# Three loads of the tail moved ahead, from the merge stage to the mLSTM stage

### Which function is being tuned?

```python
h = rmsnorm(x, norm_mix_pre)
z = h @ w_in                      # aq ak av mq mk mv mo gates ga gm
a_out = axial_gqa(aq, ak, av, q_norm, k_norm) @ w_attn_o
m_out = bidir_mlstm(mq, mk, mv, mo, gate_pre, b_if, mlstm_norm) @ w_mlstm_o
merged = sigmoid(ga) * a_out + sigmoid(gm) * m_out
x = x + rmsnorm(merged @ w_out, norm_mix_post)
h = rmsnorm(x, norm_ffn_pre)
u = h @ w_up
gate = dwconv_centred(u[..., :D_FF], conv_w, conv_b)
y = (gelu(gate) * u[..., D_FF:]) @ w_down
return x + rmsnorm(y, norm_ffn_post)
```

### Which lines change?

The first gain and the core's own rows are loaded in the loop over the heads, at the last head, behind its neg_tri and a wait for the last far sum (summed, 12); own rows first. The second gain is loaded behind the wait for m_weighed at the loop's end. The three waits for branches are gone, and load_gain is defined ahead of the loop.

```diff
+            def load_gain(i, name, done):
+                pool.dma_start(tail_gain[0:QT, i, :], small[name].partition_broadcast(QT)).then_inc(done, 16)
+
             for n in range(MH):
 
                 after(pool, decayed, n)
@@
                                        negA[:, d * MH + n:d * MH + n + 1, :].to_broadcast([P, 2, OWN]),
                                        ALU.add).then_inc(logs_made, 1)
+                if n == MH - 1:
+
+                    pool.wait_ge(summed, 2 * NFAR)
+                    pool.dma_start(x_own[0:QT, :, :], x_rows.rearrange("(t p) d -> p t d", p=QT)).then_inc(tail_in, 16)
+                    load_gain(0, "norm_mix_post", tail_in)
 
                 after(pool, m_weighed, n)
@@
             pool.wait_ge(m_weighed, MH)
 
-            def load_gain(i, name, done):
-                pool.dma_start(tail_gain[0:QT, i, :], small[name].partition_broadcast(QT)).then_inc(done, 16)
-
-            pool.wait_ge(branches, 3)
-            load_gain(0, "norm_mix_post", tail_in)
-            pool.wait_ge(branches, 4)
-            pool.dma_start(x_own[0:QT, :, :], x_rows.rearrange("(t p) d -> p t d", p=QT)).then_inc(tail_in, 16)
-            pool.wait_ge(branches, 5)
             load_gain(1, "norm_ffn_pre", tail_in)
```

### What does the profiler show before the change?

The page is one execution under the profiler, slowest core; times in us unless marked ns, Lnnn a source line. Parts: engine busy times, 40 slices in busy tenths (PEclk is TensorE's granted clock), DMA queues, the critical chain, the costliest instruction groups (busy, mean ns, idle before and its releaser), DMA issues.

```text
span 540.7 us, 8444 instructions; the slowest of 8 cores (530.1 to 540.7 us)
## 1 busy us (share of the span) xinstructions
PE 497.8 (92%) x3138; PEld 446.2 (83%) x3138; DVE 390.2 (72%) x710; ACT 299.8 (55%) x542; POOL 52.2 (10%) x74
## 2 busy tenths in 40 slices
PE   3799778999999999999998987969999999999995
PEld 3797758899999888988897976749998889988893
DVE  3777996999952426656778856686877877788775
ACT  6747768766634325343645635556655555556552
POOL 0004310000242000312012110020000000000000
PEclk9899979999999999999989997987999999999999
DMA  6654143222150004000423497635666666677742
GB/s 173 211 194 137 60 139 111 79 78 77 52 173 1 1 0 157 2 0 1 155 79 118 128 244 220 220 117 160 204 204 205 212 209 215 200 205 215 212 143 64
DMA packets 22472, 72.69 MB, mean 134 GB/s; under 512 B 3759, under 2 KB 4023, under 8 KB 22432
## 3 DMA queue, kind: packets, MB, share of 16 engines
q1 hardware_dynamic: 21568, 69.17, 41.2%
q0 software_dynamic: 864, 2.99, 2.0%
HBM read 71.29 MB, written 0.86 MB: 133 GB/s over the span
## 4 chain that ended last, share of the span: by engine, by line
PE 77%; DVE 7%; DMA 7%; ACT 3%; issue 2%; POOL 1%; SPq 0%; DVEq 0%; POOLq 0%; ACTq 0%
PE ps L213 17%; PE ps L205 14%; PE ps L207 13%; PE ps L206 13%; PE ps L214 8%; DMA w_raw<-in_weights 4%; DMA x_in_t<-in_x_t 3%; PE ps L1900 3%; DVE w_lo L1119 2%; PE ps L1888 2%; PE ps L1879 2%; PE ps L1902 1%; PE ps L1880 1%; ACT w_hi L686 1%; PE ps L1989 1%
## 5 line engine op out<-in xcount | busy, mean ns | idle before, releaser
L1119 DVE TENSOR_TENSOR w_lo<-w_raw,w_hi 128x1024 fp32r<-128x1024 f32 (+3 forms) x125 | 147.3, 1181 | 58.6 <-ACT w_hi L686 57.9
L213 PE MATMUL ps<-h,w_hi 128*128 128x416 f32 x512 | 159.5, 372 | 4.2 <-issue 1.8
L686 ACT ACTIVATE w_hi<-w_raw 128x1024 fp32r<-128x1024 f32 (+3 forms) x125 | 127.4, 1022 | 42.0 <-DMA w_raw<-in_weights 27.0
L214 PE MATMUL ps<-h,w_lo 128*128 128x208 f32 x512 | 133.3, 260 | 0.0
L213 PEld LDWEIGHTS ps<-h,w_hi 128*128 128x128 f32 x512 | 97.5, 190 | 8.5 <-issue 5.1
L214 PEld LDWEIGHTS ps<-h,w_lo 128*128 128x128 f32 x512 | 99.1, 194 | 1.2
L205 PE MATMUL ps<-w_hi,h 128*128 128x512 f32 (+3 forms) x208 | 75.0, 361 | 11.4 <-DVE w_lo L1119 7.9
L207 PE MATMUL ps<-w_lo,h 128*128 128x512 f32 (+3 forms) x208 | 74.0, 356 | 0.0
L206 PE MATMUL ps<-w_hi,h 128*128 128x512 f32 (+3 forms) x208 | 73.9, 356 | 0.0
L205 PEld LDWEIGHTS ps<-w_hi,h 128*128 128x128 f32 (+1 forms) x208 | 41.2, 198 | 16.9 <-issue 9.0
L207 PEld LDWEIGHTS ps<-w_lo,h 128*128 128x128 f32 (+1 forms) x208 | 41.1, 198 | 5.4
(11 more groups left out here) (258 smaller groups left out, 981.8 us busy)
## 6 DMA issues: line engine op xcount, KB each, us to landing
w_raw<-in_weights SPq DMA_DIRECT2D x114, 512.0 KB, 4.5
x_in_t<-in_x_t SPq DMA_DIRECT2D x7, 512.0 KB, 6.3
w_raw<-in_weights SPq DMA_DIRECT2D x8, 256.0 KB, 3.7
negA<-negA_scratch POOLq DMA_DIRECT2D x1, 832.0 KB, 4.9
x_own<-in_x_rows POOLq DMA_DIRECT2D x1, 832.0 KB, 10.7
out_y<-y_n SPq DMA_DIRECT2D x4, 208.0 KB
w_raw<-in_weights SPq DMA_DIRECT2D x2, 408.0 KB, 8.9
x_in_t<-in_x_t SPq DMA_DIRECT2D x2, 256.0 KB, 4.9
```

Source lines behind the costliest of these rows:

```text
L213: pe.matmul(out, w_hi, x, start=first, stop=False, skip_group_check=True)
L214: return pe.matmul(out[:, 0, :], w_lo, x[:, 0, :], start=False, stop=last, skip_group_check=True)
L686: act.activation(w_hi[:, c % RING, 0:width(c)], raw[:, c % RAW, 0:width(c)], ACT.Copy).then_inc(w_hi_done, 1)
L1119: dve.tensor_tensor(w_lo[:, c % RING, 0:n], raw[:, c % RAW, 0:n], w_hi[:, c % RING, 0:n].bitcast(F32), ALU.subtract).then_inc(w_split, 1)
```

### How long did it take before?

| | us |
|---|---|
| median of three runs | 540.65 |
| the three runs | 541.89, 537.27, 540.65 |
| the profiled execution | 542.87 |
| its span, core 0 (the slowest) | 540.7 |
| spans of the other cores | 530.1 to 534.8 |
| TensorE busy, core 0 | 497.8 |
| VectorE busy, core 0 | 390.2 |

### Faster or slower?

The kernel now needs 1.1% less time.

The changed kernel takes 533.99 us, the median of four runs (532.23 to 534.86), against 540.32 of the kernel before in the same sessions (four runs, 537.27 to 541.89): a ratio of 0.9894, 95% interval 0.9852 to 0.9935. It is 6.3 us faster. The profiled execution took 534.86 us around a span of 532.7.

What follows compares the result with a forecast made beforehand. TensorE, 92% busy, was taken to bound the kernel, stalling in the merge stage on late weights. Terms -7.8 + 1.0 + 0.4 = -6.4 us took the median 540.65 to 534.3 us, range 531.0 to 540.0.

Steps and rivals of the forecast that it cites:

- The loads cause the stall: Merge stage: three GpSimd loads in flight make weight chunks land about 3 to 4 us late, and TensorE waits for them.
- The term of -7.8: Merge stage: stall taken away, 5.4 us of TensorE gaps before w_lo plus 2.4 us of slow clock; bounds 0 and 8.5.
- the prediction's mark: Sign of being right: fourth branch's end to TensorE's end before the tail's norms takes 35 to 36 us, not 43.
- The term of +1.0 for the ring: Merge stage: three raw weight buffers, 6.8 us a round against TensorE's 6.55, give back 1.0 us; bounds 0 and 4.7.
- The term of +0.4 for the new place: Last far sum, about 267 us: x_own overlaps a weight transfer in flight by at most 0.6 us, costing 0.4; bounds 0 and 5.5.
- the cover named in the prediction: ScalarE after the last far sum: next chunk converted at 270.05, next work due at 276.31, 4 us of room.
- the prediction had 1.7 to 2.3: Sign of being right: TensorE's waits at 270 us stay at 1.7 to 2.3 us.
- have longer still: Chunks behind the next one at the new place: ScalarE converts nothing between 270.05 and 276.31, so they have more room.
- The sum: Whole kernel: -7.8 + 1.0 + 0.4 = -6.4 us, giving 534.3 against the median, 536.5 for the profiled execution.
- The ring taking over: Rival, merge stage: chunks land in 5.5 us under load, not 4.5, so 4.7 us is given back: 538.0; chance 0.18.
- the loads not being the cause: Rival, merge stage: all eight cores fetch weights at once, so the stall stays: 540.7; chance 0.12.
- a price of several us at the new place: Rival, last far sum: a weight chunk 5.5 us late plus slow clock costs 7.9 us: 541.8; chance 0.08.

Runs made afterwards that it cites:

- experiment 1: Changed kernel without the three loads, GpSimd filling x_own and the two gains with constants; 531.53 us, ratio 0.9877 to the kernel before.
- experiment 2: Kernel before with the core's own rows loaded a second time at the old place (832 KB more, into x1); 542.56 us, ratio 1.0068.
- experiment 6: Kernel before with the same three loads issued by SyncE in its queue of weights, at about the old times; 538.52 us, ratio 0.9989.
- experiment 3: Changed kernel with only the own rows early, both gains back behind the third and fifth branch; 533.92 us, ratio 0.9914 to the kernel before.
- experiment 11: Changed kernel with the own rows back in the merge stage in two 416 KB halves behind branches 3 and 5, gains early; 534.42 us, ratio 0.9911.
- experiment 10: The changed kernel itself measured once more beside the kernel before; 531.30 us, ratio 0.9858.
- experiment 7: Changed kernel with the second and third gain (832 KB) also loaded at the new place; 533.84 us, ratio 0.9900 to the kernel before.
- experiment 8: Changed kernel with 832 KB of doubled loads at the new place (half the own rows into x1, the third gain); 534.51 us, ratio 0.9912.
- experiment 9: Kernel before with the own rows in four 208 KB pieces behind branches 1 to 4, gains behind 5 and 6; 537.33 us, ratio 0.9963.
- experiment 5: Changed kernel with all three loads in a row right behind the last root of the mLSTM stage; 539.06 us, ratio 1.0005 to the kernel before.
- experiment 4: Changed kernel with only the gains early, the own rows back behind the fourth branch; 537.57 us, ratio 0.9977 to the kernel before.

### Why the prediction came out, point by point

- **The loads cause the stall: shown.** Taking them out of the kernel gives a stage 4.1 us shorter, doubling one 4.4 us longer, and the queue doesn't matter (experiments 1, 2, 6).
- **The term of -7.8.** Between the two slowest cores it holds and is even a little short: 8.0 us at the x1 row, and from the fourth branch's end to TensorE's end before the tail's norms 34.7 us (313.06 to 347.75) where it was 43.3; the prediction's mark was 35 to 36. But core 0 was the hardest hit of eight, with gaps of 5.4 where the mean is 4.0; by the mean core the losses were 4.0 + 2.2 = 6.2 us, the stage became 5.2 and the span 5.5 shorter (533.2 to 527.6). Core 0 before and core 6 after took head 3's norm at about 299 us, all other cores at 291.0 to 295.7; which core comes late differs from run to run. So the slowest core need not be the one with the largest stall, and for the median the term was probably 1 to 2 us too large. That is argued: in experiments 3 and 11 the slowest core wasn't the latest one but the one with the longest stage (54.3 us).
- **The term of +1.0 for the ring: mis-sized.** It measured nothing. The landings do pace the ring: ScalarE waits for 15 of the 21 chunks that it converts from 301 us on, by 0.2 to 1.6 us. Rows of its timeline after:

```profile
311.98 1.06 ACT L686 ACTIVATE w_hi<-w_raw 128x1024 fp32r<-128x1024 f32 x1 [1.20 <-DMA w_raw<-in_weights]
...
317.98 1.06 ACT L686 ACTIVATE w_hi<-w_raw 128x1024 fp32r<-128x1024 f32 x1 [0.76 <-DMA w_raw<-in_weights]
...
321.79 1.06 ACT L686 ACTIVATE w_hi<-w_raw 128x1024 fp32r<-128x1024 f32 x1 [1.17 <-DMA w_raw<-in_weights]
```

  But TensorE has no gap. The landings shown above are 4.74, 4.12, 3.84, 3.76 and 4.93, mean 4.28 us and not 4.5, so a round is 4.28 + 2.31 = 6.6 us against 6.55, and the margin that I called nothing to spare is kept on all eight cores (gaps 0 to 0.5 us). The mistake was to charge 1.0 us for a margin of which my own working said that it holds, from a median that had the slow landings in it.
- **The term of +0.4 for the new place: about nothing.** The overlap is there, as predicted. The weights' transfer in flight and what hangs on it, after:

```profile
264.53 5.48 DMA w_raw<-in_weights
270.03 1.07 ACT w_hi L686
```
```profile
272.65 1.06 ACT L686 ACTIVATE w_hi<-w_raw 128x1024 fp32r<-128x1024 f32 x1 [0.89 <-DMA w_raw<-in_weights]
276.34 0.60 ACT L963 ACTIVATE m_raw<-ps 104x516 f32<-104x516 f32 x1 [2.63 <-PE ps L1991]
```
```profile
272.90 0.34 PE L205 MATMUL ps<-mq_hi,mk_hi 128*128 128x208 f32 x1 [1.19 <-DVE state L1448]
```

  x_own is issued 0.7 us before the transfer lands (0.6 predicted), and that one takes 5.48 us where it took 6.01. The next chunk is late by 0.89 us, and ScalarE then still has 2.63 us to wait for TensorE: the cover named in the prediction. Core 6's last far sum comes 2.2 us later than core 0's did, so the positions are shifted by that. TensorE waits 1.19 us and not 1.73; the prediction had 1.7 to 2.3. The larger delay came behind that: the prediction priced only the transfer in flight, and what x_own and the gain did to the next ones (9.9 us each) it covered with the words that they "have longer still". They had, with 1.9 us to spare.
- **The sum.** -6.4 predicted, -6.3 measured between the medians, where the interval allows 3.5 to 8.0; measured again it was 0.9858, or -7.7 (experiment 10), and the profiled executions lie 8.0 apart (542.87 and 534.86, for a forecast of 536.5). So agreement within 0.1 us is luck. By the mean core two errors cancel: some 1.5 us too much taken away, and 1.4 us added for two costs that measured about nothing. By the two slowest cores only the second error is there, and the forecast fell 1.6 us short.
- **The rivals.** The ring taking over, the loads not being the cause and a price of several us at the new place are all refuted: no landing of a weight chunk in core 6's merge stage over 5 us, a stage as short as without loads, and 50.4 us for the mLSTM stretch against 50.8. With 1.7 times the bytes (experiments 7 and 8) the stretch was 0.6 to 0.9 us longer, which may be a price.
- **What the prediction didn't see:** that the own rows alone carry nearly the whole stall, because they go at once. Its account priced the three loads together, and read the transfer of 7.30 us, issued at 307.14, as one beside x_own; it had landed by 314.44, and for most of its time the load beside it was the first gain (issued at 309.89), with x_own only from 313.31.

### What carries over to other kernels?

A load that nobody waits for can still be the cause of the wait that counts: look at what lands late beside it. Place such loads by the stretch in which the DMA engines are idle and no conversion is due, not just earlier; if they must stay in a stretch that lives from chunk to chunk, cut them and issue them some steps apart (here 1.4 to 2.3 us in place of 4.3 to 4.9; four pieces close behind one another, experiment 9, saved only 0.8). And size a loss on the mean of the cores where the slowest core is slow for another reason.

### What did the runs show of the hardware?

- **A burst delays every chunk beside it; the chain shows only those that are waited for.** In the chain of the kernel after, the transfers of weights in the merge stage take 3.76 to 4.93 us. In the kernel before, all six chunks issued from 307 to 322 us are late (list of DMA issues, core 0):

```profile
w_raw<-in_weights SPq DMA_DIRECT2D x4, 512.0 KB, 7.6
...
w_raw<-in_weights SPq DMA_DIRECT2D x2, 256.0 KB, 7.0
```

  The waited-for 512 KB chunk takes 8.59 us beside 832 KB, 12.52 beside 1,664 KB (experiment 2), and 11.76 right behind 1,664 KB in experiment 5, with the DMA engines 0.96 busy at 279 GB/s.
- **Behind a longer gap the clock was lower.** After gaps of 3.23 and 5.57 us the granted clock was 0.50 (1.2 GHz) for about 5 us. After the wait of 1.73 us at 271.32 in the kernel before it was 0.68 over the next five, and after the wait of 1.19 us at the same point in the kernel after it was 1.00:

```profile
272.00:277.00 5.00, 5.00 (x33) 5.00 (x32) 1.82 (x5) 0.61 (x1) 0.65 (x2) 0.68 0.60 203
```
```profile
273.00:277.00 4.00, 4.00 (x36) 3.99 (x37) 2.46 (x7) 1.31 (x2) 0.61 (x2) 1.00 1.03 239
```

  The first of these rows is of the kernel before, core 0, the second of the kernel after, core 6. In experiment 9 core 2 had gaps of 3.9 us in four waits, the longest 2.2, and no clock loss; in experiment 4 one gap of 4.4 us on core 4 stands with a clock loss of 3.2.
- **Core 0 lost there too.** Those five microseconds at 0.68 cost it 1.6 us, and no load of GpSimd was in flight; from its last neg_tri to the norm it took 53.0 us, the others 49.5 to 50.9.
